# Hybrid retention and SSD block: running sums spread to all partitions by DMA and subtracted on VectorE, in place of selector products on TensorE

### What does this kernel compute?

```python
a_cs = jnp.cumsum(dt * a.reshape(SSD_GROUPS, SSD_HPG), axis=2)     # running sums, 16 heads
xdt = xs * dt[..., None]
seg = a_cs[:, :, :, None] - a_cs[:, :, None, :]                    # pairwise differences
lmat = jnp.exp(jnp.where(causal, seg, -jnp.inf))
cb = jnp.einsum('bclgn,bcsgn->bclsg', cm, bm)
y_diag = jnp.einsum('bclsgr,bcsgrp->bclgrp', cb[..., None] * lmat, xdt)
```

### Which lines change?

The running sums of a pair are copied from PSUM, stored to DRAM (`acs_out`), and read back by a DMA that gives every partition the same 8 KB of a tile (`seg_in`). VectorE subtracts the row's own sum per head, after a minimum that keeps the exponent at or under zero (`decay_rows`, 16 instructions a tile), and the causal mask is now a product on CB (`CBm`). `decays` and `splits` are gone. The two `seg` buffers take the place of half of `w1lo`, so six blocks of W1 instead of four are loaded at the start of the W_out stage.

```diff
     w1lo = ca([T, 4, D_FF], BF16)  ->  w1lo = ca([T, 2, D_FF], BF16); seg; w1mid = ca([T, 2, D_FF], BF16)
     # sync
+            def acs_out(g):
+                k = g - NPP
+                sp.wait_ge(s("acsT"), k + 1)
+                sp.dma_start(out=acs_d[g, :].rearrange("(j h l) -> h j l", j=2, h=16), in_=acsT[g % 2][0:16, :, :]).then_inc(s("acs_out"), 16)
+            def seg_in(t):
+                g, j, f = pair(t), slot(t), t - NP
+                sp.wait_ge(s("acs_out"), 16 * (g - NPP + 1))
+                if f >= 2:
+                    sp.wait_ge(s("LT"), 4 * (f - 1))
+                sp.dma_start(out=seg[f % 2][:].rearrange("p h l -> p (h l)"), in_=acs_d[g, j * 2048:(j + 1) * 2048].unsqueeze(0).to_broadcast([T, 2048])).then_inc(s(f"seg_in{f % 2}"), 16)
             for f in range(NF):
                 g = NPP + f // 2
                 if f >= 1:
                     ys_out(f - 1)
+                if f % 2 == 0 and g + 1 < NPAIR:
+                    acs_out(g + 1)
+                if f + 2 < NF:
+                    seg_in(NP + f + 2)
     # gpsimd, at the start of W_out
-            for i in range(8):
-                kc, c = 4 + i // 2, (i % 2) * 2048
+            for i in range(12):
+                kc, c = 2 + i // 2, (i % 2) * 2048
     # tensor
-            def decays(t, q):
...
-                decays(t, 0)
-                decays(t, 1)
                 if more:
                     unit(g + 1, 4 * j)
                 CB(t)
-                decays(t, 2)
-                decays(t, 3)
     # scalar
             def L_out(f, q):
-                act.wait_ge(s("seg"), 4 * f + q + 1)
+                act.wait_ge(s("seg"), 16 * f + 4 * q + 4)
...
-                act.activation(out=LT[...], in_=bank(5 + q % 2), func=AF.Exp).then_inc(s("LT"), 1)
+                act.activation(out=LT[...], in_=seg[f % 2][:, 4 * q:4 * q + 4, :]..., func=AF.Exp).then_inc(s("LT"), 1)
     # vector
-            def splits(g):
...
+            def sums_out(g):
...
+                dve.tensor_copy(out=acs[i][:], in_=bank(3)[:, 96:128]).then_inc(s("acs"), 1)
+                dve.tensor_copy(out=acsT[i][0:16, :, :], in_=bank(3)[0:16, 128:384].rearrange("p (j l) -> p j l", j=2)).then_inc(s("acsT"), 1)
+            def decay_rows(t):
+                g, j, f = pair(t), slot(t), t - NP
+                dve.wait_ge(s(f"seg_in{f % 2}"), 16 * (f // 2 + 1))
+                dve.wait_ge(s("acs"), g - NPP + 1)
+                for h in range(16):
+                    a = acs[g % 2][:, 16 * j + h:16 * j + h + 1]
+                    dve.tensor_scalar(out=seg[f % 2][:, h, :], in0=seg[f % 2][:, h, :], scalar1=a, scalar2=a, op0=ALU.min, op1=ALU.subtract).then_inc(s("seg"), 1)
             def weigh(f, half):
+                if half == 0:
...
+                    dve.tensor_tensor(out=CBm[:], in0=hd(bank(7), 4), in1=mask.unsqueeze(1).to_broadcast([T, 4, T]), op=ALU.mult).then_inc(s("CBm"), 1)
...
-                                      in1=bank(7)[:, q * T:(q + 1) * T]...
+                                      in1=CBm[:, q, :]...
                 if t < NT - 1:
                     H_add(NPP + f, (0,))
                     x_step(t + 1)
                     H_add(NPP + f, (1,))
+                if t + 1 < NT:
+                    decay_rows(t + 1)
-                for i in range(f, 20, NF):
+                for i in range(f, 18, NF):
     # vector, W_out: scaling of the late W1 blocks
-                if f >= NF - 4:
-                    kc = f - (NF - 4)
-                    dve.wait_ge(s("w1hi_in"), 16 * 8)
-                    rows_by(w1hi[:, kc, :], 28 + kc, "w1hi")
+                for kc in range(2, 8):
+                    if f == NF - 4 + kc // 2:
+                        dve.wait_ge(s("w1hi_in"), 16 * 12)
+                        rows_by(w1(kc), 24 + kc, "w1hi")
```

More of the change, by code:

```diff
@@ L34, in _cst_layout @@
     return lay, off
-CSTB_N = 128 + 512 + 1024 + 1024 + 16
+CSTB_N = 128 + 128 + 1024 + 1024
 def host_constants():
@@ L58, in host_constants @@
     Ls = (np.arange(T)[:, None] > np.arange(T)[None, :]).astype(np.float64)
[L59 to L63, removed]
+    mask = np.where(np.arange(T)[None, :] >= np.arange(T)[:, None], 1.0, 0.0)
+    cstb = np.concatenate([np.eye(T), mask, DT.reshape(T, -1), Gq.reshape(T, -1)], axis=1)
     return dict(U=U, Ls=Ls, kd=kd, sd1=np.exp(lg * T), sd4=np.exp(lg * 4 * T), cstb=cstb.astype(ml_dtypes.bfloat16))
@@ L126, in build_program @@
     hm_d = nc.dram_tensor("hm_scr", [NF * T, D], F32, kind="Internal").ap()
+    acs_d = nc.dram_tensor("acs_scr", [NPAIR, 4096], F32, kind="Internal").ap()
     hT_d = nc.dram_tensor("hT_scr", [NF // 2 * T, 2048], BF16, kind="Internal").ap()
@@ L170, in build_program @@
     wO = ca([T, 16, D], BF16)
-    w1lo = ca([T, 4, D_FF], BF16)
+    w1lo = ca([T, 2, D_FF], BF16)
+    A2_ = ca.off
+    seg = [ca([T, 16, T], F32) for _ in range(2)]
+    ca = Carve(arena, A2_, A1)
+    w1mid = ca([T, 2, D_FF], BF16)
     ca = Carve(arena, W0, W1)
@@ L181, in build_program @@
     LT = ca([T, 16, T], BF16)
-    T3 = [ca([T, 256], BF16) for _ in range(2)]
-    Tn3 = [ca([T, 256], BF16) for _ in range(2)]
-    r3 = ca([T, 256], F32)
+    acsT = [ca([T, 2, T], F32) for _ in range(2)]
+    CBm = ca([T, 4, T], F32)
     dtp = [ca([T, 64], F32) for _ in range(2)]
-    da3 = [ca([T, 2, 96], F32) for _ in range(2)]
+    da2 = [ca([T, 32], F32) for _ in range(2)]
     dec = [ca([T, 96], F32) for _ in range(2)]
+    acs = [ca([T, 32], F32) for _ in range(2)]
     H = ca([T, D], F32)
@@ L228, in build_program @@
     ident = cstb[:, 0:128]
[L229 to L232, removed]
+    mask = cstb[:, 128:256]
+    DTt = cstb[:, 256:1280]
+    Gq = cstb[:, 1280:2304]
     nw = C("nw")
@@ L237, in w1 @@
     def w1(kc):
-        return w1lo[:, kc, :] if kc < 4 else w1hi[:, kc - 4, :]
+        return w1lo[:, kc, :] if kc < 2 else w1mid[:, kc - 2, :] if kc < 4 else w1hi[:, kc - 4, :]
     def pair(t):
@@ L354, in _ @@
                     hS_in(g + 2)
+            acs_out(NPP)
+            seg_in(NP)
+            seg_in(NP + 1)
             for f in range(NF):
@@ L535, in _ @@
             pool.memset(halo[:], 0.0).then_inc(s("halo0"), 1)
-            for k in range(2):
-                pool.memset(da3[k][:], 0.0).then_inc(s("da0"), 1)
             pool.memset(H[:], 0.0).then_inc(s("H0"), 1)
@@ L586, in y_rstd @@
                 root(st[:, 28:32], st[:, 24:28], "y_rstd")
-            perm = -(-24 // NPP)
+            perm = -(-20 // NPP)
             for g in range(-1, NPP):
@@ L591, in _ @@
                 if g >= 0:
-                    for i in range(g * perm, min(24, (g + 1) * perm)):
+                    for i in range(g * perm, min(20, (g + 1) * perm)):
                         w_mid(i)
@@ L625, in _ @@
                 pool.wait_ge(s(f"ys_out{k}"), 16 * (NF // 2))
-            for i in range(8):
-                kc, c = 4 + i // 2, (i % 2) * 2048
-                pool.dma_start(out=w1hi[:, kc - 4, c:c + 2048], in_=w_ff1[kc * T:(kc + 1) * T, c:c + 2048]).then_inc(s("w1hi_in"), 16)
+            for i in range(12):
+                kc, c = 2 + i // 2, (i % 2) * 2048
+                pool.dma_start(out=w1(kc)[:, c:c + 2048], in_=w_ff1[kc * T:(kc + 1) * T, c:c + 2048]).then_inc(s("w1hi_in"), 16)
             for i in range(32):
@@ L790, in steps @@
                     if g - 1 >= NPP:
-                        pe.wait_ge(s("T3"), g - NPP)
+                        pe.wait_ge(s("acsT"), g - NPP)
                 for j in range(2):
@@ L799, in sums @@
                 pe.wait_ge(s("da"), g + 1)
-                da = da3[g % 2][:, :, 0:16]
+                da = da2[g % 2][:]
                 pe.matmul(bank(3)[:, 32:64], lhsT=C("ones"), rhs=da, start=True, stop=(g >= NPP), skip_group_check=True)
                 if g < NPP:
-                    pe.matmul(bank(3)[:, 32:48], lhsT=C("ones"), rhs=da3[g % 2][:, 1, 0:16], start=False, stop=True, skip_group_check=True)
+                    pe.matmul(bank(3)[:, 32:48], lhsT=C("ones"), rhs=da2[g % 2][:, 16:32], start=False, stop=True, skip_group_check=True)
                 last = pe.matmul(bank(3)[:, 64:96], lhsT=C("Ls"), rhs=da, start=True, stop=(g >= NPP), skip_group_check=True)
                 if g < NPP:
-                    last = pe.matmul(bank(3)[:, 64:80], lhsT=C("ones"), rhs=da3[g % 2][:, 1, 0:16], start=False, stop=True, skip_group_check=True)
+                    last = pe.matmul(bank(3)[:, 64:80], lhsT=C("ones"), rhs=da2[g % 2][:, 16:32], start=False, stop=True, skip_group_check=True)
                 else:
@@ L809, in sums @@
                     for j in range(2):
-                        last = pe.matmul(bank(3)[0:96, 128 + j * T:256 + j * T], lhsT=da3[g % 2][:, j, :], rhs=C("U"),
+                        last = pe.matmul(bank(3)[0:16, 128 + j * T:256 + j * T], lhsT=da2[g % 2][:, 16 * j:16 * j + 16], rhs=C("U"),
                                          start=True, stop=True, skip_group_check=True)
@@ L894, in state_F @@
                 if half == 0:
```

(49 more changed lines are left out.)

### Where does the old version spend its time?

How to read it: one execution, slowest core, us unless ns; L and a number is a source line. 1 busy time by engine, 2 the same in 40 slices (tenths; PEclk the granted TensorE clock), 3 DMA queues, 4 the chain that set the end, 5 groups by cost and what they waited for, 6 DMA issues and landing times.

```text
span 3209.5 us, 66254 instructions; the slowest of 8 cores (3195.3 to 3209.5 us)
## 1 busy us (share of the span) xinstructions
PE 2981.2 (93%) x23080; PEld 1990.2 (62%) x23080; DVE 1295.8 (40%) x2022; ACT 1325.5 (41%) x2402; POOL 1103.1 (34%) x1438
## 2 busy tenths in 40 slices
PE   4999999999979999999999996689799999999998
PEld 2455555555568788777777774334466667676765
DVE  4355777767612222455555443122212222122211
ACT  2344544454445555666666664123222212121221
POOL 4777777777622221344444444101000000000000
PEclk9999999999989999999999997899899999999999
DMA  8933212222121320000000001998501111111100
GB/s 162 210 123 115 70 62 71 61 78 65 41 56 42 67 54 21 21 22 25 28 27 25 28 18 43 227 259 254 172 34 59 41 40 60 40 60 40 60 34 27
DMA packets 86575, 236.14 MB, mean 74 GB/s; under 512 B 9584, under 2 KB 17904, under 8 KB 86256
## 3 DMA queue, kind: packets, MB, share of 16 engines
q1 hardware_dynamic: 70128, 196.22, 18.5%
q0 software_dynamic: 16128, 35.69, 7.1%
HBM read 191.53 MB, written 76.02 MB: 83 GB/s over the span
## 4 chain that ended last, share of the span: by engine, by line
PE 82%; ACT 7%; DMA 6%; issue 2%; DVE 1%; POOL 1%; SPq 0%; ACTq 0%; DVEq 0%; POOLq 0%
PE ps L688 19%; PE ps L1096 14%; PE ps L1112 14%; PE ps L821 8%; PE ps L841 7%; PE ps L1078 5%; PE ps L830 3%; PE ps L647 3%; DMA hm_scr<-arena 2%; ACT L1242 2%; ACT arena L1242 2%; DMA arena<-xin 1%; DMA arena<-ysT_scr 1%; PE ps L861 1%; PE ps L741 1%
## 5 line engine op out<-in xcount | busy, mean ns | idle before, releaser
L688 PE MATMUL ps<-arena 128*128 128x512 bf16 x3104 | 697.7, 381 | 27.4 <-DVE arena L1388 23.1
L688 PEld LDWEIGHTS ps<-arena 128*128 128x128 bf16 x3104 | 298.4, 98 | 370.5 <-issue 40.9
L1096 PE MATMUL ps<-arena 128*128 128x256 bf16 x4096 | 451.1, 273 | 11.8 <-DMA arena<-hT_scr 11.8
L452 POOL TENSOR_SCALAR st<-st 128x1 f32<-128x1 f32 (+2 forms) x193 | 44.6, 231 | 1204.7 <-ACT arena L1370 878.0
L1112 PE MATMUL ps<-arena 128*128 128x512 bf16 x2048 | 444.6, 379 | 0.0
L821 PE MATMUL ps<-arena 128*128 128x256 bf16 x3680 | 442.2, 274 | 0.0
L1096 PEld LDWEIGHTS ps<-arena 128*128 128x128 bf16 x4096 | 401.4, 98 | 62.2 <-issue 12.0
L821 PEld LDWEIGHTS ps<-arena 128*128 128x128 bf16 x3680 | 357.3, 98 | 51.4
L1378 ACT ACTIVATE arena<-ps 128x512 bf16<-128x512 f32 x256 | 152.9, 597 | 480.7 <-PE ps L1096 477.7
L1112 PEld LDWEIGHTS ps<-arena 128*128 128x128 bf16 x2048 | 200.4, 98 | 238.2
L477 POOL TENSOR_TENSOR arena<-arena 128x512 bf16<-128x512 f32 x194 | 244.4, 1273 | 177.4 <-DVE arena L1417 176.3
(11 more groups left out here) (138 smaller groups left out, 3950.0 us busy)
## 6 DMA issues: line engine op xcount, KB each, us to landing
arena<-xin SPq DMA_DIRECT2D x97, 512.0 KB, 5.5
hnT_scr<-arena SPq DMA_DIRECT2D x33, 512.0 KB, 2.7
arena<-hnT_scr SPq DMA_DIRECT2D x33, 512.0 KB, 3.2
hm_scr<-arena SPq DMA_DIRECT2D x32, 512.0 KB, 7.0
arena<-hm_scr SPq DMA_DIRECT2D x32, 512.0 KB, 5.9
out<-arena SPq DMA_DIRECT2D x32, 512.0 KB, 2.7
arena<-aux SPq DMA_DIRECT2D x65, 128.0 KB, 3.1
arena<-w_in POOLq DMA_DIRECT2D x32, 256.0 KB, 14.8
```

Of the source, the lines that this page charges most:

```text
L688: last = pe.matmul(bank(n % 3), lhsT=hnT[pair(t) % 2][:, kc, j:j + T], rhs=wR[:, kc, c0:c0 + 512], start=(kc == 0), stop=(kc == 7))
L1096: last = pe.matmul(bank(k % 4)[:, j * 256:(j + 1) * 256], lhsT=w1(kc)[:, c0:c0 + T], rhs=hTC[p % 2][:, kc, :], start=(kc == 0), stop=(kc = ...
```

### How fast was the old version?

| | us |
|---|---|
| median of 3 runs | 3212.3 (3210.95 to 3308.21) |
| the profiled execution | 3211.01 |
| its span, slowest core | 3209.5 |
| PE, ACT, DVE, POOL busy | 2981.2, 1325.5, 1295.8, 1103.1 |

### What was predicted before the run?

The prediction took TensorE to bound the loop over own tiles: 109 us saved, less 15 us of new waits at the convolution and 19 us at W_out's start, is 75 us off, giving 3137 us, range 3098 to 3190 us.

### Did it help?

The edit cost 3.6% of the run time.

The changed kernel takes 3325.5 us (3322.8 to 3328.3, 4 runs) against 3212.1 us: 3.6% slower, ratio 1.0356, 95% interval 1.0338 to 1.0374. TensorE has less work, and the loop over own tiles is longer. In some executions a group of cores runs at a lower granted clock and takes longer; the ratios here leave such executions out, and where one was profiled the turn is read on a core free of it.

The account below looks back on a forecast made before the run.

Parts of the forecast that it names:

- TensorE bounds the loop: Loop over own tiles: TensorE sets the 22.2 us turn; removing selector products saves 3.4 us a turn, 109 us.
- a new wait at the convolution: Loop, ahead of the convolution: TensorE arrives earlier and waits for ScalarE about half a microsecond a turn, 15 us in all.
- A subtraction costs 0.2 to 0.3 us: VectorE, 16 added instructions a tile: some 0.2 to 0.3 us each, 3.5 to 4.6 us with CBm, less splits.
- Most stands where it now waits for ScalarE: VectorE's turn: most added work fills its present waits for ScalarE; busy some 16 of 18.8 us, not yet the bound.
- 19 us for W1 at W_out's start: Start of W_out: two more W1 blocks, 4 MB at 259 GB/s, cost some 16 us, plus 3 us scaling.
- The way to a slower kernel: VectorE in the loop: 0.6 us an instruction makes a 24 us turn, about 3290 us; chance of slower 0.06.

### Why was the prediction wrong?

The main cause of the slowdown: 16 subtractions per tile went into VectorE's in-order row at a place where the other engines wait for what stands behind them, and took 7.3 us there. With the subtractions alone left out, the kernel took 3219.9 us instead of 3325.5 us and a turn 21.94 us instead of 25.30 us. Nearly all of the loss lies in every second turn, the one that begins by making the steps (the scan's dt) of the next pair of tiles: 29.75 us instead of 22.81 us, against 21.44 instead of 21.15 us in the others. And nothing paid for it, since taking the selector products off TensorE saved nothing: without the subtractions the turn is as long as the 21.93 us of the kernel before.

Point by point:

- **"TensorE bounds the loop", so 3.4 us a turn and 109 us lie on the path that sets the end.** This step failed: 94 us were to be left in the loop (109 less 15), and none came. The size of the work was right. At the same granted clock of 0.99 TensorE's busy time in 31 turns is 79 us shorter without the selector products, 2.55 us a turn (636.5 us before, 557.4 us with the subtractions left out and ScalarE's work cut). But TensorE, busy 94% of the loop, did not set the turn of 21.93 us (22.2 us by the prediction's count) alone; a closed path through two engines had nearly the same length. From the last gate product, ScalarE works some 10 us without a gap (copies, two table loads, exponentials, squares) before TensorE gets the convolution's output, and TensorE then needs some 10.5 us to the end of the next turn's last gate product. The selector products lay beside ScalarE's half. What gave it away was in the trace of before: in nearly every turn of the loop TensorE waited for ScalarE, 24.3 us in 30 waits for exponentials ahead of the selector products and 13.5 us in 30 waits for the convolution's output, although it was the busiest engine. Cutting a few of ScalarE's copies and squares to an eighth, with the selector products gone, brought the turn to 19.88 us and the kernel to 3156.2 to 3159.9 us; the same cut with the selector products in place brought it to 21.26 us. So the products cost 1.38 us a turn once ScalarE's half is shorter, and 0 as the kernel stood. The prediction did allow for a new wait at the convolution, half a microsecond a turn. In the changed kernel without subtractions the waits there grew from 13.5 to 61.4 us, 1.5 us a turn; those ahead of the running sums, 28.5 us or 0.9 us a turn, and the slower products behind them, 22 us or 0.7 us a turn, were not in the sum.
- **A subtraction costs 0.2 to 0.3 us, 3.5 to 4.6 us a tile.** Right for the instruction by itself: 0.264 us, 4.23 us a tile, with GpSimd's two large products cut short. (With its 0.7 us for the mask and 1 us off for the splits, 16 times 0.2 to 0.3 us is 2.9 to 4.5 us, not 3.5 to 4.6 us.) Wrong where it stood: 7.26 us, because two of the 16 lasted 1.68 and 2.06 us while GpSimd ran a product. Cutting those products brought the turn from 25.30 to 23.39 us and the kernel to 3285 to 3292 us.
- **"Most stands where it now waits for ScalarE".** This failed too, and at 104 us in the loop it is the larger error. The block ended VectorE's turn, and the first instruction behind it was the step of the next pair, for which ScalarE and then TensorE wait: 98.7 us in 15 waits ahead of the running sums, 28.5 us with the subtractions left out. Moved ahead of the sums of y, the block left 34.2 us there and made a new wait of 46.8 us ahead of the transposes of x; the turn was 23.99 us and the kernel took 3285.5 to 3305.6 us. So VectorE's idle time, 46% of the loop before, could not take the block at either place without another engine waiting; other places were not tried.
- **19 us for W1 at W_out's start.** Right in kind: six blocks instead of four, with nothing else changed, lengthened the span by 11.8 us, and the chain shows the stores waiting; the ratio of 1.0026 (0.9964 to 1.0087) does not tell it from zero by itself. The 16 us in it mix two counts: two blocks are 4 MB as f32 in DRAM, but the profile counts each of the four transfers as 512 KB of bf16, 2.1 MB in all, and by its 259 GB/s that is some 8 us (an estimate). With the 3 us of scaling it comes to 11 us.
- **The way to a slower kernel, 0.6 us an instruction and 3290 us.** Near in number, by another mechanism: the subtractions took 0.45 us on average, but from waiting for GpSimd and not from the instruction; VectorE's own work did not fill the turn (555.0 us of 784.2 us in the loop), the steps behind the block came late; and there was no saving of TensorE to set against it.

How the 3.36 us a turn divide is known only in part. By TensorE's times, 1.9 us are more idle time and 1.5 us are the same products at a lower granted clock (0.87 in the loop, 0.96 without the subtractions, 0.99 before). By cause, 1.91 us go without GpSimd's overlap and 1.31 us in another place; the two were not tried together.

### What carries over to other kernels?

A busy engine bounds a loop only if no closed path through its waits on others is as long: before moving work off it, follow one turn around and see whether the engine waits anywhere in every turn, however briefly. Idle time of the engine that takes the work is free only if nobody waits for what stands behind the new instructions in its row; read the first thing behind them and who waits for it. And a row of short SBUF instructions on VectorE can be held by GpSimd's products beside it (16 took 7.26 us instead of 4.23 us here), so count those products in the same stretch.

### What did the runs show of the hardware?

- Sixteen VectorE subtractions of 128x128 f32 from SBUF to SBUF in a row took 4.23 us, 0.264 us each, with GpSimd's two large products cut short. One beside a GpSimd product of 1.9 us lasted 1.68 or 2.06 us; GpSimd's products kept their 1.9 us.
- TensorE's granted clock fell with the waits: 1.00 in 1500 to 1700 us before, which is 2.4 GHz throughout, and 0.86 in the changed kernel, a mix of 2.4 and 1.2 GHz. The sixteen products of a unit took 3.43 us at 1581.73 us, soon after a wait of 2.35 us, 3.60 us at 1607.35 us after one of 6.75 us, and 1.91 us at 1561.33 us.
- The DMA that gives 128 partitions the same 8 KB, 1 MB in all, landed in 6.7 us in the changed kernel (middle of 32). In the kernel without subtractions the loop's transfers came to 72 GB/s, and the turn was 21.94 us.
